# Squares of K and Q in the first stage: VectorE's program in place of GpSimd's

## The edit

The function `squares` moves from POOL's program of the first stage to DVE's, with its waits, operands and semaphores as they were. In DVE's program it stands at the same step of the list.

```diff
--- before.py
+++ after.py
@@ -761,6 +761,16 @@
         ins.then_inc(s_S, 1)
 
     def dve_first(e, own):
+        def squares(u):
+            what, g = u
+            src = KT[:, :, g * 512:(g + 1) * 512] if what == "kT" else QT[:, :, (g - 4) * 512:(g - 3) * 512]
+            for c in range(4):
+                m = 4 * norm_no[u] + c
+                e.wait_ge(s_eva, act_after[what, g, c])
+                if m >= 4:
+                    e.wait_ge(s_nmm, m - 3)
+                e.tensor_tensor(out=sqb[c], in0=src[:, c, :], in1=src[:, c, :], op=ALU.mult).then_inc(s_sqd, 1)
+
         own.up(e.memset(onesf, 1.0))
         own.up(e.memset(S_f, 0.0))
         own.up(e.memset(S_b, 0.0))
@@ -772,6 +782,8 @@
                 dve_read(e, x)
             elif what == "state":
                 dve_state(e, x)
+            elif what == "squares":
+                squares(x)
             elif what == "norm":
                 i = norm_no[x]
                 e.wait_ge(s_nmm, 4 * (i + 1))
@@ -849,16 +861,6 @@
                 e.wait_ge(s_pj, place["vr", far_at[k - 4]] + 1)
             e.dma_start(out=xfar[k % 4].rearrange("p c t -> p (c t)"), in_=xt[tiles[far_at[k]][1]]).then_inc(s_xfar[k % 4], 16)
 
-        def squares(u):
-            what, g = u
-            src = KT[:, :, g * 512:(g + 1) * 512] if what == "kT" else QT[:, :, (g - 4) * 512:(g - 3) * 512]
-            for c in range(4):
-                m = 4 * norm_no[u] + c
-                e.wait_ge(s_eva, act_after[what, g, c])
-                if m >= 4:
-                    e.wait_ge(s_nmm, m - 3)
-                e.tensor_tensor(out=sqb[c], in0=src[:, c, :], in1=src[:, c, :], op=ALU.mult).then_inc(s_sqd, 1)
-
         for q in range(4):
             load_cols(1, q)
             load_x(q)
@@ -883,8 +885,6 @@
             elif what == "load_x":
                 for k in x:
                     load_x(k)
-            elif what == "squares":
-                squares(x)
             elif what == "taps":
                 b = x
                 if b == 0:
```

## What the kernel has to compute

```python
def layer(x):
    q_a, k_a, v_a, q_r, k_r, v_r, g_r = split(x @ w_in)          # 1024 -> 7 x 512
    o_att = mix_dilations([dilated_branch_prompt(q_a, k_a, v_a, w, d, rel_bias)
                           for w, d in ((128, 1), (512, 4), (2048, 16))])
    o_ret, state = retention_prompt(rotary(q_r, pos), rotary(k_r, pos) * 128 ** -0.5, v_r)
    heads = concat(o_att, retention_output(o_ret, g_r))
    x1 = layernorm(ALPHA * x + heads @ w_out)
    return layernorm(ALPHA * x1 + square(relu(x1 @ w_up)) @ w_down)

def softmax_stats(logits):
    m = logits.max(-1)
    p = exp(logits - m)
    s = p.sum(-1)
    return p / s, m + log(s)
```

## Where the time went without the edit

| what | value |
|---|---|
| time, median of 3 runs | 1320.2 us (1316.27 to 1325.89) |
| the profiled execution's own time | 1323.99 us |
| its span, slowest core (4) | 1322.3 us |
| spans of the 8 cores | 1300.5 to 1322.3 us |
| busy over the span: PE, DVE, ACT, POOL | 1079.7, 563.8, 370.3, 580.3 us |
| busy 50 to 200 us (150 us): PE, DVE, ACT, POOL | 128.87, 44.87, 35.79, 89.04 us |
| busy 200 to 300 us (100 us): PE, DVE, ACT, POOL | 97.76, 34.61, 29.74, 55.67 us |
| granted PE clock, 50:100, 100:150, 150:200, 200:300 | 0.95, 0.83, 1.00, 1.00 |
| squares on POOL (L860) | 48 instructions, from 43.0 to 313.0 us |

### Profiler output for the unedited kernel

How to read it: one execution, slowest core, us unless ns; L and a number is a source line. 1 busy time by engine, 2 the same in 40 slices (tenths; PEclk the granted TensorE clock), 3 DMA queues, 4 the chain that set the end, 5 groups by cost and what they waited for, 6 DMA issues and landing times.

```text
span 1322.3 us, 22436 instructions; the slowest of 8 cores (1300.5 to 1322.3 us)
## 1 busy us (share of the span) xinstructions
PE 1079.7 (82%) x6883; PEld 549.7 (42%) x6998; DVE 563.8 (43%) x1394; ACT 370.3 (28%) x567; POOL 580.3 (44%) x704
## 2 busy tenths in 40 slices
PE   2687889999349999997525279998999899999995
PEld 1344546443215555554412135444444444444442
DVE  0131324223636678788637410467017701760022
ACT  0121222322014555565512123111322133213200
POOL 5374756544003334447631146332672267225722
PEclk9797999999669999999557689999999999999998
DMA  9789865975245565554569988321782278106501
GB/s 150 126 123 159 139 107 90 198 172 134 75 117 129 139 153 135 140 166 147 174 192 196 187 156 141 65 73 72 129 158 71 78 136 163 49 32 119 89 32 48
DMA packets 97818, 163.87 MB, mean 124 GB/s; under 512 B 11068, under 2 KB 53308, under 8 KB 96680
## 3 DMA queue, kind: packets, MB, share of 16 engines
q0 software_dynamic: 31952, 74.24, 35.8%
q1 hardware_dynamic: 63440, 79.79, 20.9%
q10 hardware_dynamic: 2312, 8.41, 1.6%
HBM read 196.74 MB, written 39.88 MB: 179 GB/s over the span
## 4 chain that ended last, share of the span: by engine, by line
PE 68%; DMA 10%; DVE 8%; issue 5%; POOL 5%; ACT 2%; POOLq 1%; SPq 1%; DVEq 0%; ACTq 0%
PE pp L1600 17%; PE pp L1573 17%; PE pp L565 14%; PE pp L541 6%; PE pp L1212 4%; PE pp L1546 4%; DMA arenaZ<-GS 3%; DMA arenaX<-w_in 2%; DMA arenaY<-c_cs 1%; PE pp L1589 1%; ACT arenaX L1289 1%; POOL arenaX L837 1%; POOL gT L860 1%; DVE arenaX L1346 1%; PE pp L1230 1%
## 5 line engine op out<-in xcount | busy, mean ns | idle before, releaser
L565 PE MATMUL pp<-arenaX,arenaY 128*128 128x512 bf16 (+2 forms) x1021 | 237.9, 377 | 25.8 <-DMA arenaX<-w_in 9.7
L1573 PE MATMUL pp<-arenaY 128*128 128x512 bf16 x999 | 232.4, 388 | 15.3 <-ACT arenaY L1656 13.1
L1600 PE MATMUL pp<-arenaX,arenaY 128*128 128x512 bf16 x1002 | 221.8, 379 | 3.5 <-POOL arenaY L1824 2.2
L1824 POOL TENSOR_TENSOR arenaY<-arenaY 128x512 bf16<-128x512 f32 x128 | 132.7, 1037 | 100.4 <-ACT arenaY L1673 100.3
L565 PEld LDWEIGHTS pp<-arenaX,arenaY 128*128 128x128 bf16 x1080 | 99.9, 100 | 144.8 <-issue 55.0
L1573 PEld LDWEIGHTS pp<-arenaY 128*128 128x128 bf16 x1024 | 99.1, 99 | 132.7 <-issue 24.4
L1600 PEld LDWEIGHTS pp<-arenaX,arenaY 128*128 128x128 bf16 x1024 | 99.7, 98 | 121.1 <-issue 3.1
L1289 ACT ACTIVATE arenaX<-pp,negm 128x1024 bf16<-128x1024 f32 x96 | 107.0, 1115 | 148.9 <-PE pp L1212 142.7
L823 POOL TENSOR_TENSOR arenaY<-arenaY 128x256 bf16<-128x256 f32 (+4 forms) x76 | 47.3, 623 | 219.3 <-DVE arenaY L740 219.0
L1673 ACT ACTIVATE arenaY<-pp 128x512 f32<-128x512 f32 x128 | 76.4, 597 | 164.2 <-PE pp L1573 123.9
L1346 DVE TENSOR_TENSOR arenaX<-arenaX,arenaY 128x1024 bf16<-128x1024 bf16 x96 | 86.9, 905 | 71.3 <-ACT arenaX L1289 68.3
(11 more groups left out here) (195 smaller groups left out, 1499.3 us busy)
## 6 DMA issues: line engine op xcount, KB each, us to landing
arenaY<-w_up POOLq DMA_DIRECT2D x64, 512.0 KB, 6.0
arenaY<-xt POOLq DMA_DIRECT2D x49, 256.0 KB, 7.0
arenaX<-VV SPq DMA_DIRECT2D x69, 130.0 KB, 3.2
OB<-arenaX SPq DMA_DIRECT2D x32, 260.0 KB, 2.3
arenaY<-OB SPq DMA_DIRECT2D x32, 260.0 KB, 3.0
arenaX<-w_down POOLq DMA_DIRECT2D x8, 1024.0 KB, 13.5
arenaX<-w_in POOLq DMA_DIRECT2D x28, 256.0 KB, 16.0
arenaX<-xt POOLq DMA_DIRECT2D x26, 256.0 KB, 6.5
```

Of the source, the lines that this page charges most:

```text
L565: ins = e.matmul(out[:, c0:512], lhsT=x_t[:, c, :], rhs=wj[j][:, c, c0:512], start=c == 0, stop=c == 7)
L1573: ins = e.matmul(ps[use % 4], lhsT=wup[rk % 4][:, k % 2, c, :], rhs=x1T[:, c, :], start=c == 0, stop=c == 7)
L1600: ins = e.matmul(ps[use % 4], lhsT=hT[:, c, t * 128:(t + 1) * 128], rhs=wdn[:, c, half * 512:(half + 1) * 512], start=c == 0, stop=c == 31)
L1824: e.tensor_tensor(out=hT[:, k, :], in0=relu_t[hk % 2], in1=relu_t[hk % 2], op=ALU.mult).then_inc(s_hT, 1)
```

## Timing with the edit

Faster: a run takes 0.8% less time than it did.

The changed kernel takes 1310.29 us (median, 1306.36 to 1315.2) beside 1322.61 us for the kernel before on the same chips: ratio 0.992, 95% interval 0.9895 to 0.9945. That is 7 to 14 us less. In some executions the cores of one die show a lower granted clock and take some per cent longer; they are left out of every time and mean here. The spans of the profiled execution's eight cores are 1292.3 to 1313.5 us.

A forecast was written before the change was run, and what follows sets the result against it. PE's first-stage waits behind POOL's in-order squares bound the gain: 8.5 - 1.5 - 0.5 to 2 gives 5 to 6.5 us, plus about 1 us for PE's clock; forecast 1314 us, range 1305 to 1321.

The forecast's parts named there:

- The main cause: First stage's halo part: POOL's in-order blocks of four squares, 4.1 us each, delay the next tile's x load and combinations, then DVE and PE.
- the one at 43 us: First block of squares, where the weights arrive; claimed not to cost the full 4.1 us.
- three halo blocks: Blocks at 79, 136 and 187 us, on the chain; about 8 to 9 us of PE's 14.3 us waits.
- the eight of the last four groups: Blocks from about 220 us, where PE has large products to run; no square on the chain, and DVE has room.
- about 1 us for PE's clock: First stage: about 1 us more saved where PE's clock stays up after a shorter gap.
- 8.5 us of PE's waits: Halo part: the squares' share of PE's 14.3 us waits for the decayed K, the saving before deductions.
- 1.5 us for DVE: Halo part: 0.5 us charged for each block DVE takes over, beside POOL's combination of the same tile.
- What the transfers take back: After the first of three savings, DMA queues are full, with a 15.8 us rotary table load; 0.5 to 2 us lost.
- What DVE pays: A 512-column square on DVE estimated at 0.45 us, a block at 1.8 us, charged 0.5 us a block.

## Review

### Why the prediction held, and where its terms were off

**The main cause.** Three blocks of four squares, 4.1 us each, stood in POOL's in-order program in front of the halo tiles' rotary combinations and x loads, and PE waited behind them. With only the four blocks of the halo groups moved to DVE (these three and the one at 43 us) the time fell by 0.66% (interval 0.35 to 0.97%), against 0.8% for the whole change. With the whole change and POOL repeating the halo's squares for nobody, the time was that of the old kernel again (ratio 1.0013). PE's waits for POOL's decayed K fell from 12.8 to 4.7 us on the mean of the cores.

**Which blocks count: right in the main.** The prediction took three halo blocks to count and the one at 43 us and the eight of the last four groups not. PE's first sum over squares, behind the block at 43 us, starts at 52.8 us before and 52.3 us after. With only the last groups' eight on DVE the stretch of their groups took 121.0 us, 121.3 before. The time then fell by 0.22% (interval -0.04 to 0.48%) and the mean span over all runs by 2.6 us, for which no cause was found.

**The size: within 1% as forecast, but the saving was put too small.** The prediction added up 5 to 6.5 us, and about 1 us for PE's clock, and forecast 1314 us and a change within 1%. The time is 1310.3 us and the change 0.8%. But the 6 us forecast lie below the measured 7 to 14 us. Inside the stage the sum fits better: PE's last sum comes 5.7 us sooner on the median core and 7.1 us on the mean. In part that is luck, as two terms were too small there, and they are of opposite sign.

**The saving per block: too small where nothing takes it back.** The prediction took 8.5 us of PE's waits, less 1.5 us for DVE, for three blocks, which is 2.3 us each. With the weights of Q, sample Q and gate loaded later in both kernels, the three stretches between PE's sums shrank by 4.5, 3.6 and 3.9 us, and the stage came to its last sum 12.7 us sooner. The waits were read rightly (8.1 us less on the mean). What comes on top is PE's clock behind them, which the prediction put at 1 us in all. PE on core 4 before the change, behind the block at 136 us, and in the changed kernel (start us, us, instruction, idle before it):

```profile
142.21 0.22 PE L580 MATMUL pp<-arenaY 128*128 128x128 bf16 x1 [3.31 <-POOL arenaY L830]
142.44 4.11 PE L565 MATMUL pp<-arenaX,arenaY 128*128 128x384 bf16 x16
```

```profile
132.97 0.22 PE L580 MATMUL pp<-arenaY 128*128 128x128 bf16 x1
133.02 2.76 PE L565 MATMUL pp<-arenaX,arenaY 128*128 128x384 bf16 x16
...
151.21 0.61 PE L565 MATMUL pp<-arenaX 128*128 128x128 bf16 x8 [1.81 <-DMA arenaX<-xt]
```

The same 16 matmuls took 4.11 us behind a wait of 3.31 us, and 2.76 us where PE had not waited: 1.35 us more for one block. The windows behind the block at 79 us show the granted clock itself (columns: window, length, busy us of PE, PEld, DVE, ACT, POOL, granted clock, DMA share, GB/s), before and then after:

```profile
80.00:85.00 5.00, 1.85 (x11) 0.70 (x9) 0.39 (x3) 0.88 (x2) 4.79 (x8) 1.00 0.24 49
85.00:90.00 5.00, 4.47 (x17) 2.13 (x17) 3.23 (x10) 0.00 (x0) 4.05 (x9) 0.66 1.03 146
```

```profile
80.00:85.00 5.00, 4.97 (x32) 2.49 (x30) 3.62 (x12) 0.92 (x3) 4.45 (x11) 1.00 0.84 111
85.00:90.00 5.00, 3.95 (x45) 2.62 (x44) 1.63 (x7) 1.01 (x3) 4.58 (x10) 1.00 1.08 160
```

PE was busy 1.85 us of five and was then granted 0.66 of full speed, so it ran in part at 1.2 GHz and in part at 2.4; in the changed kernel it stayed busy and at 1.00. By the Trainium skill, "TensorE: Matmul & The Clock Gate", section "What's actually happening", the array's clock is halved by default and activity releases it; the trace agrees, 0.66 behind the pause and 1.00 without it.

Not every block costs clock. Behind the third one on the same core PE had waited 2.63 us, and 16 matmuls of 128x512 took 3.61 us, at a granted clock of 1.00:

```profile
192.78 0.22 PE L580 MATMUL pp<-arenaY 128*128 128x128 bf16 x1 [2.63 <-POOL arenaY L830]
193.01 3.61 PE L565 MATMUL pp<-arenaX,arenaY 128*128 128x512 bf16 x16
```

Over the stage, the clock's cost is PE's busy time times the part of the clock that was not granted, summed over windows of 2 us from 54 to 300 us. On the mean of the cores it fell from 6.2 to 4.3 us, so in the change itself the clock gave back 1.9 us. With the later loads it fell from 4.4 us to nothing. There the waits for the decayed K (12.8 to 5.4 us) and the clock together make 11.8 of the 12.4 us by which the last sum came sooner on the mean.

**What the transfers take back: too small inside the stage, and in another place.** The prediction put 0.5 to 2 us on it, out of the first block's saving. The first block's saving was kept whole: 5.0 us at PE's second sum. It is the second and third blocks whose savings went. The stretch from the second to the third sum took 51.4 us before and 51.3 us after, although the block of squares had left it, and the one after it 52.4 and 51.6 us. PE's waits for x of the far tiles rose from 1.6 to 4.7 us on the mean, and those for the bias table's rows from 1.6 to 2.7 us; one wait for x is the last line of the second fence of this part. With twelve weight loads of 256 KB moved to later tiles the waits for x did not rise (2.7 and 2.0 us), and the same change was worth 12.7 us at the stage's end in place of 5.7, on the mean of the cores 12.4 in place of 7.1. So 5 to 7 us of the possible saving went to the transfers, by the marks of one execution of each kernel. The whole kernel's time does not show it: the change is worth 0.8% with the loads at either place, and the mean span over all runs falls by 10.9 us with the loads where they were and by 11.0 us with the later loads (standard error of the difference about 1.2). That the kernel loses anything to the transfers is therefore not shown, and 5 us or more are unlikely.

Nor does the mean share of the DMA engines tell where a saving is lost. It was 1.03 from 89 to 141 us, where the second block's saving went. But it was only 0.75 before and 0.80 after from 141 to 193 us, where the third one's went, and with the later loads it was 0.99 in both kernels from 140 to 190 us, where the third one's was kept. What goes with the loss is PE's wait for a transfer.

**What DVE pays.** A square was put at 0.45 us, and took 0.48 on the mean: 0.41 in the blocks of the last groups and 0.61 in the three halo blocks that count, so that a block there took 1.9 to 2.5 us of DVE's time and not 1.8. Beside it POOL's instructions lengthen (core 4 of the changed kernel, timeline around the block at 76 us):

```profile
76.46 1.94 DVE L772 TENSOR_TENSOR gT<-arenaZ 128x512 bf16<-128x512 bf16 x4
76.69 0.49 POOL L835 TENSOR_TENSOR arenaY<-arenaY 128x128 bf16<-128x128 f32 x1 [6.49 <-DVE arenaY L740]
...
77.16 0.63 POOL L836 TENSOR_TENSOR arenaY<-arenaY 128x128 bf16<-128x128 f32 x1
...
77.99 0.95 POOL L842 TENSOR_TENSOR arenaY<-arenaY 128x256 bf16<-128x256 bf16 x1 [0.20 <-POOL arenaY L836]
```

The decay of 256 columns took 0.95 us here and 0.67 us where DVE made no square. Without any squares PE's last sum came 6.4 us sooner still on the median core, but the time was no lower (ratio 0.9935, interval 0.9898 to 0.9972, against 0.992), and the mean span over all runs was 1.3 us lower with a standard error of 1.2. So the 1.5 us charged for DVE is neither confirmed nor refuted.

**What stays open.** The measured time fell by 7 to 14 us; PE's last sum came 5.7 us sooner on the median core and 7.1 us on the mean. Where the rest was won is not known: behind the last sum the two kernels take 994.5 and 992.6 us, and the mean span of one execution differs from the next of the same kernel by some 2 us. The third stretch also moved by 2 us between kernels in which nothing was changed there, so its 0.8 us is rough.

### What to carry to other kernels

Work for a far consumer that stands in an in-order engine's program costs what stands behind it; find the engine whose next instruction feeds the critical chain, and move the block from there, even if its result was never late. Add to such a wait what PE's clock loses after it, here 1.9 us in all. Then look in the changed kernel for new waits of PE for transfers, since they take back a part of the saving in the stage; the mean DMA share of a stretch did not tell where. Moving a load that isn't needed yet was worth over half as much as the change (later loads alone gave 0.6%, together with the change 1.35%). And compare the whole kernel's time over several runs before a loss read from marks of one execution is believed.

### What the hardware showed that was not expected

A pause of 3.3 us on PE cost another 1.35 us in the 16 matmuls behind it, 40% of the pause once more, while a pause of 2.63 us on the same core cost nothing more. The length of the pause alone does not settle it: in the kernel before with the later weight loads, PE on core 4 paused 2.59 us up to 130.3 us, and from 130 to 132 us it was granted 0.52 and 0.50. POOL's bf16 product of 128x256 went from 0.67 to 0.95 us while DVE made squares, 0.94 or 0.95 us on each of the eight cores, and DVE's squares from 0.41 us, the median, to at most 0.95 us. By the Trainium skill, "GPSIMD Engine Reference", section "1. Specifications", the two engines share their SBUF interfaces, with contention from DVE instructions that have two SBUF inputs; a square is such an instruction, and the trace agrees.
